# Expert steps reordered by count with 15 half-size blocks, and a context feed-forward moved between them

### What is the reference?

```python
def expert_block(args):                      # one expert: three 1024x1024 products
    xe, e = args
    gu = xe @ w_gate_up[e] + b_gate_up[e]
    g = jnp.minimum(gu[:, :D_FF], SWIGLU_LIMIT)
    u = jnp.clip(gu[:, D_FF:], -SWIGLU_LIMIT, SWIGLU_LIMIT)
    act = (u + 1.0) * (g * jax.nn.sigmoid(SWIGLU_ALPHA * g))
    return act @ w_down[e] + b_down[e]
...
for l in range(DEPTH_2):                     # DEPTH_2 = 2, D_FF_2 = 4096
    last = l == DEPTH_2 - 1
    modc = jax.nn.silu(c_ctx) @ ada_w[l] + ada_b[l]
    ...
    h2 = modulate(rms_norm_2(x, ffn_pre_g[l]), sh2, sc2)
    x = x + g2 * rms_norm_2(sq_relu_mlp(h2, w_ff1[l], w_ff2[l]), ffn_post_g[l])
    if not last:
        ...
        hc2 = modulate(rms_norm_2(xc, ffn_pre_g[l]), shc2, scc2)
        xc = xc + gc2 * rms_norm_2(sq_relu_mlp(hc2, w_ff1[l], w_ff2[l]), ffn_post_g[l])
```

### What was edited?

Experts (all but number 0) are sorted by how many tokens they have. The less busy half goes to the even places 2 to 30 ("narrow"), with blocks of 32 slots: four 32-column groups of TensorE take 256 output columns each. The busiest is still last with 128. VectorE makes the order, the permuted slot tables and the row bases. The heavy steps gain 32 of the context feed-forward (16 for each of its two matrices) and 8 of modulation sums, now 90, in up to three or four places of an expert step. The first later layer's feed-forward then has 256 columns, as the last layer's, and the last layer's first products are made in two halves of 128 tokens.

```diff
+SLIM = CAP // 2
+NARROW = LASTB // 2
+def narrow(e):
+    return 0 < e < LASTB and e % 2 == 0
...
-SUMS_IN = (1, 2, 4, 5, 6, 8, 9, 10)
-FOLD_AT = {12: 3}
+FOLD_AT = {2: 3}
...
-LATE = 16
+LATE = 24
...
-         + [("wo", i) for i in range(4)])
-PLACES = ("A", "l1", "B", "l2", "l3")
+         + [(w, "conv", i) for i in range(4) for w in ("gate", "out")] + [("mod", i) for i in range(8)]
+         + [("wo", i) for i in range(4)]
+         + [(w, 4 * g + i) for g in range(4) for w in ("ff1", "ff2") for i in range(4)])
+PLACES = ("l0", "A", "l1", "A2", "B", "l2", "B2", "l3")
+HEAVY_PLACES = ("A", "A2", "B", "B2")
+def heavy_places(e):
+    if e == START:
+        return ("B",)
+    return HEAVY_PLACES if narrow(e) else ("A", "A2", "B")
+def weight(e):
+    return 5 if narrow(e) else 4
...
+                if kind == "mod":
                     for k in range(KD):
-                        if kind in ("gv", "qkv", "wo"):
+                        ins = mm(ps[64 * (k % 2):64 * (k % 2) + 64, b, 0:SEQ], condb[:, k, :], w[:, k, :], start=(k < 2), stop=(k >= KD - 2))
+                for j in range(0 if kind == "mod" else 2):
+                    for k in range(KD):
...
+            def slim_product(tag, e, k, bank, src, ci, start):
+                w = expert_chunk(e, ci, k % 2 == 0)
+                for m in range(4):
+                    i = mm(ps[fourth(m), bank, 0:256], src[:, k % 2, fourth(k // 2)], w[:, 2 * (k % 2) + m // 2, 256 * (m % 2):256 * (m % 2) + 256],
+                           start=start, stop=(k == KD - 1))
+                return i
...
-            def busiest():
-                V.max(most, counts[:, 1:NE]).then_inc(*mark("vector_steps"))
...
+            def arrange():
+                STT(keys, counts, float(NE), iotae, ALU.mult, ALU.add).then_inc(*mark("vector_steps"))
+                TT_(grid, across(keys), down(keys), ALU.is_lt).then_inc(*mark("vector_steps"))
+                V.tensor_reduce(rank, grid, AX, ALU.add).then_inc(*mark("vector_steps"))
...
+                TT_(grid, across(posn), down(iotae), ALU.is_equal).then_inc(*mark("vector_steps"))
...
+                picked(ordered, iotae)
+                V.tensor_copy(order[:, 0:NE], ordered).then_inc(*mark("vector_steps"))
+                V.tensor_copy(flag[:, 0:1], stat("over")).then_inc(*mark("vector_steps", "flag"))
+                for t in range(TT):
+                    picked(slotp[:, :, t], slot[:, 0:NE, t])
+                picked(onehotp, onehot[:, 0:NE])
...
-                nf = 2 * TT if l == 0 else TT
+                nf = TT
...
+                if l:
+                    parts(CH["cg", l], (L, "cg"), "h", "xn")
+                for g in range(1 if l else 0, 4):
...
-                if l == 0:
-                    turned_rows((L, "h2", 0), (L, "xn2"), TT, 2 * TT)
...
-                    n = N if l == 0 else P
+                    n = P
```

More of the change, by code:

```diff
@@ L144, in _place @@
     place, done, n = {}, {}, 0
-    first = START * len(PLACES) + 2
-    heavy = list(HEAVY)
+    first = START * len(PLACES)
+    heavy = [s for s in HEAVY if s[0] != "mod"]
+    side = [s for s in HEAVY if s[0] == "mod"]
+    place_heavy = []
+    slots = sum(len(heavy_places(e)) * weight(e) for e in range(START, NBLK))
+    passed = 0
     for pos in range(first, (NBLK + 8) * len(PLACES)):
@@ L151, in _place @@
         ready = lambda s: all(done.get(d, now) <= now - (14 if s == ("mu",) else 2) for d in after.get(s, []))
[L152 to L157, removed]
+        if w in HEAVY_PLACES:
+            if w not in heavy_places(e):
+                continue
+            passed += weight(e)
+            quota = -(-passed * len(HEAVY) // (slots - 6))
+            if len(place_heavy) < quota:
+                for line in (heavy, side):
+                    if line and ready(line[0]):
+                        place[e, w] = line.pop(0)
+                        place_heavy.append(place[e, w])
+                        done[place[e, w]] = now
+                        break
         else:
@@ L164, in _place @@
                     break
-    assert not heavy and not light, (heavy, light)
+    assert not heavy and not side and not light, (heavy, side, light)
+    HEAVY[:] = place_heavy
+    assert all(e < LASTB for (e, w), step in place.items() if step[0] in ("ff1", "h2")), place
     return place
@@ L198, in _plan @@
         for ci in range(CPE):
-            for w in "AB" if ci == 8 else "":
+            for w in HEAVY_PLACES if ci == 8 else ():
                 if (e, w) in PLACE:
@@ L204, in _plan @@
     for e in range(NBLK, NBLK + 8):
-        for w in "AB":
+        for w in HEAVY_PLACES:
             if (e, w) in PLACE:
@@ L482, in build @@
         counts = v(B1 + 13717, NE)
-        most = v(B1 + 13749, 8)
+        slotp = v(B1 + 13157, NE, TT)
+        posn = v(B1 + 13397, NE)
+        caps = v(B1 + 13429, NE)
+        onehotp = v(B1 + 13717, NE)
+        grid = v(12800, NE, NE)
+        grid2 = v(7168, NE, NE)
+        small = v(13824, 8, NE)
+        at_part = v(7168, TT, TOPK, NE)
         came = [v(at_, D) for at_ in (25088, 26112, 18880, 19904)]
@@ L917, in context_heavy @@
                 key = ("C",) + step
-                b = claim("context_second" if second else "context", key)
+                b = claim("context_second" if second and HEAVY.index(step) % 2 else "context", key)
                 if step == ("cg", 0):
@@ L999, in work @@
                         totals_begin(e)
-                    if step and place in "AB":
-                        context_heavy(step, place == "B" and e < STORED)
+                    if step and place in HEAVY_PLACES:
+                        context_heavy(step, e < STORED)
                     elif step:
@@ L1019, in half, with fourth, slim_project, slim_biases @@
                 return slice(CAP * h, CAP * h + CAP)
+            def fourth(m):
+                return slice(SLIM * m, SLIM * m + SLIM)
+            def slim_product(tag, e, k, bank, src, ci, start):
[4 more added lines that the diff above has]
+                return i
+            def slim_project(tag, e, name, bank, first):
+                for k in range(KD):
+                    i = slim_product(tag, e, k, bank, xT, first + k // 2, False)
+                    if k % 2:
+                        i.then_inc(*mark("weights_used", (tag, "chunk", first + k // 2), *([(tag, name)] if k == KD - 1 else [])))
+            def slim_biases(tag, before):
+                pe.wait_ge(*before("row"))
+                for bank, n in ((GATE, 0), (UP, 2)):
+                    for m in range(4):
+                        r = slice(NE * (n + m // 2), NE * (n + m // 2) + NE)
+                        i = mm(ps[fourth(m), bank, 0:256], pickrow[r, 0:SLIM], bgu[r, 256 * (m % 2):256 * (m % 2) + 256], start=True, stop=False)
+                i.then_inc(*mark("biases_added", (tag, "bias")))
             def project(tag, e, name, bank, first):
@@ L1067, in turn_rows @@
                     pe.wait_ge(*at((tag, "xe")))
-                for c in range(4):
+                for c in range(2 if narrow(n) else 4):
                     i = nc.tensor.transpose(ps[:, TURN, c * P:(c + 1) * P], xes[n % 2][:, c * P:(c + 1) * P], ident)
@@ L1116, in wide_block @@
                 work("l2")
+                work("B2")
                 pe.wait_ge(*at((tag, "actT")))
@@ L1144, in expert @@
                     pe.wait_ge(*before("y"))
-                biases(tag, before)
-                project(tag, e, "gate", GATE, 0)
+                slim = sums and narrow(e)
+                if slim:
+                    slim_biases(tag, before)
+                    slim_project(tag, e, "gate", GATE, 0)
+                else:
+                    biases(tag, before)
+                    project(tag, e, "gate", GATE, 0)
                 if e:
@@ L1163, in expert @@
                 turn_rows(tag, e + 1 if sums else 0)
+                work("l0")
                 work("A")
                 work("l1")
+                work("A2")
                 if weighed:
@@ L1184, in expert @@
                 work("l2")
+                work("B2")
                 pe.wait_ge(*at((tag, "actT")))
-                for k in range(KD):
+                for k in range(KD if slim else 0):
+                    i = slim_product(tag, e, k, APART, actT, 8 + k // 2, k == 0)
+                    if k % 2:
+                        i.then_inc(*mark("weights_used", (tag, "chunk", 8 + k // 2)))
+                for k in range(0 if slim else KD):
                     w = expert_chunk(e, 8 + k // 2, k % 2 == 0)
@@ L1362, in _ @@
                     later_sums(REST // MODG)
[L1364 to L1377, removed]
                 def mixed(t, g):
@@ L1767, in exchanged @@
                 dve.wait_ge(*last("vector_steps"))
-                TT_(temp, each(busy), last_.to_broadcast([P, n, NE]), ALU.mult).then_inc(*mark("vector_steps"))
+            limits, bases = small[:, 6, :], small[:, 7, :]
+            def arrange():
```

(118 more changed lines are left out.)

367 lines of the change are left out of this document (189 added, 178 removed), and 3 rows, old and new, of the table after.

### What does the profiler show before the change?

How to read it: one execution, slowest core, us unless ns; L and a number is a source line. 1 busy time by engine, 2 the same in 40 slices (tenths; PEclk the granted TensorE clock), 3 DMA queues, 4 the chain that set the end, 5 groups by cost and what they waited for, 6 DMA issues and landing times.

```text
span 2910.3 us, 34525 instructions
## 1 busy us (share of the span) xinstructions
PE 2800.7 (96%) x13162; PEld 1888.5 (65%) x13162; DVE 1467.8 (50%) x3147; ACT 485.7 (17%) x979; POOL 112.3 (4%) x149
## 2 busy tenths in 40 slices
PE   4989999999999999999999999999999999999998
PEld 3555455555555554554587668688888867576897
DVE  6764111444442121111368965567664789755666
ACT  1222100122211010000012041120110120411211
POOL 0000000000000000000100002000000000021000
PEclk9979999999999999999999999999999999999999
DMA  8567999999999999999954314343331644145442
GB/s 345 218 246 276 374 415 411 410 407 401 404 402 403 407 375 421 415 410 413 370 191 168 145 59 172 139 145 116 116 116 58 235 176 147 50 159 195 167 174 87
DMA packets 109667, 752.35 MB, mean 259 GB/s; under 512 B 13024, under 2 KB 13408, under 8 KB 22464
## 3 DMA queue, kind: packets, MB, share of 16 engines
q1 hardware_dynamic: 92736, 682.66, 59.0%
q0 software_dynamic: 9696, 52.72, 4.9%
q10 hardware_dynamic: 7072, 14.76, 1.3%
HBM read 739.84 MB, written 10.24 MB: 258 GB/s over the span
## 4 chain that ended last, share of the span: by engine, by line
PE 86%; DVE 9%; DMA 2%; issue 1%; ACT 1%; POOL 0%; DVEq 0%; SPq 0%; ACTq 0%; POOLq 0%
PE ps L701 16%; PE ps L1026 14%; PE ps L1422 9%; PE ps L1428 9%; PE ps L935 8%; PE ps L1189 8%; PE ps L713 5%; PE ps L931 3%; PE ps L1386 2%; DVE area L2338 2%; PE ps L1374 1%; PE ps L733 1%; DMA ring<-stream 1%; PE ps L762 1%; PE ps L1036 1%
## 5 line engine op out<-in xcount | busy, mean ns | idle before, releaser
L701 PE MATMUL ps<-area,ring 128*128 128x256 f32 x2432 | 534.0, 382 | 1.4 <-ACT area L3053 1.1
L701 PEld LDWEIGHTS ps<-area,ring 128*128 128x128 f32 x2432 | 465.7, 192 | 67.8 <-ACT area L3053 1.5
L1026 PE MATMUL ps<-ring,area 128*64 128x512 f32 x1784 | 395.5, 595 | 3.4 <-DMA ring<-stream 3.4
L1026 PEld LDWEIGHTS ps<-ring,area 128*64 128x64 f32 x1784 | 125.2, 137 | 268.5 <-issue 257.4
L935 PE MATMUL ps<-area,ring 128*128 128x256 f32 x1024 | 226.5, 379 | 0.0
L935 PEld LDWEIGHTS ps<-area,ring 128*128 128x128 f32 x1024 | 192.1, 190 | 24.9
L1189 PE MATMUL ps<-ring,area 128*64 128x512 f32 x872 | 196.3, 599 | 4.3 <-ACT area L2966 4.3
L2338 DVE SCALAR_TENSOR_TENSOR area<-area,cols 128x256 f32<-128x256 f32 x480 | 198.8, 478 | 1.1
L713 PE MATMUL ps<-ring,area 128*128 128x512 f32 x448 | 194.8, 595 | 0.0
L1422 PE MATMUL ps<-ring,area 128*128 128x256 f32 x768 | 173.0, 379 | 0.0
L1422 PEld LDWEIGHTS ps<-ring,area 128*128 128x128 f32 x768 | 145.7, 190 | 19.7
(11 more groups left out here) (412 smaller groups left out, 3010.0 us busy)
## 6 DMA issues: line engine op xcount, KB each, us to landing
ring<-stream SPq DMA_DIRECT2D x584, 1024.0 KB, 9.3
area<-stream SPq DMA_DIRECT2D x42, 1024.0 KB
area<-shared_modulation POOLq DMA_DIRECT2D x32, 1024.0 KB, 6.8
area<-modulation SPq DMA_DIRECT2D x16, 1536.0 KB, 6.5
expert_rows<-area ACTq DMA_DIRECT2D x62, 128.0 KB, 7.2
area<-stream POOLq DMA_DIRECT2D x4, 1024.0 KB, 15.0
area<-gain_rows POOLq DMA_DIRECT2D x5, 512.0 KB, 4.0
x<-x_tiles ACTq DMA_DIRECT2D x1, 1024.0 KB, 12.6
```

The costliest lines, as they stand in the source:

```text
L701: i = mm(ps[:, b, 0:n], w[:, k % 4, j * P:(j + 1) * P], rhs(k), start=(k == 0), stop=(k == 4 * kgs - 1))
L1026: i = mm(ps[half(h), bank, :], xT[:, k % 4, half(k // 4)], w[:, 2 * (k % 2) + h, :], start=False, stop=(k == KD - 1))
```

### How long did it take before?

| what | value |
|---|---|
| time, median of 3 | 2906.67 us (2904.83 to 2907.99) |
| the profiled execution | span 2910.3 us |
| PE (TensorE matmul) busy | 2800.7 us, 96% of the span |
| DVE (VectorE) busy | 1467.8 us, 50% |
| chain that ended last | PE 86%, DVE 9%, DMA 2% |
| moved by DMA | 752.35 MB, mean 259 GB/s |
| idle of PE ended by ring chunks at the expert products (L1026) | 3.4 us |
| PE idle before the first expert's bias (L1036, at 280.06 us) | 3.60 us, ended by VectorE |
| VectorE's exchange of expert places, L1785 to L1774 | 272.68 to 279.78 us |
| one VectorE operation on 128x1024 (L2570) | 1.22 us |
| 302 to 1468 us, the expert steps | summed from the windows: about 466 MB |

### What happened to the run time?

The kernel now needs 2.1% more time.

The kernel with the change takes 2968.59 us (median; 2961.93 to 2971.29), the kernel before 2905.75 us beside it. The ratio is 1.0214, with a 95% interval of 1.0199 to 1.0228: 62.8 us slower, where 87 us less had been forecast.

The account below looks back on a forecast made before the run. The prediction took TensorE to set the time wherever the change acts, with DMA also full between the experts. It summed 2907 - 195 (later layers) + 98 (experts) + 10 (start) = 2820 us, between 2796 and 2858.

Parts of the forecast that it names:

- Between the experts: plus 98 us: Expert stretch: TensorE's added work, plus 84 us, and DMA's added bytes, 96 us, both full, so a little over the larger.
- The rival named as strongest: Expert stretch: chunks, row gathers and uneven steps hold the stream to about 370 GB/s, plus 199 us; slower had chance 0.04.
- Fifteen narrow blocks save 156 us, if the four column groups run side by side: Expert products: each narrow block saves half of 20.8 us of TensorE's time, 156 us in all.
- The later layers: minus 195 us: First later layer: feed-forward with 256 instead of 512 columns saves 192 us, the context rows' transposes ahead 3 more.
- Start: plus 10 us: Before the experts: ordering puts eleven VectorE operations of 1.22 us where 7 us stood, while TensorE waits; plus 10 us.

### Why was the prediction wrong?

**The main cause.** Sending 15 experts through half-size blocks halved the time of their products but not their weights. From a full expert's down product to the next narrow expert's up product, TensorE now wants 12 chunks of 1.05 MB in 14 us, while the stream brings one in 2.5 us and the ring holds eight. A full ring would just bridge this, but it is not full there, as the full expert's first two products took eight chunks shortly before: in one stretch of 53 us from a narrow expert's down product to the next narrow expert's up product, TensorE began 26 chunks, and DMA moved about 20 though it ran at its full share for the last 45 of the 53 us. Then come up to four context steps that use one chunk in 7 us each, in which the ring fills and DMA nearly stands (its share fell to 0.23). TensorE waited 46 us for chunks in the narrow products, where in the kernel before it waited 3 us for them in all the expert products, and its clock fell behind the waits of ten of the fifteen narrow experts. With a quarter of the bytes for the narrow up products, the kernel took 2885.6 instead of 2968.6 us: 83 us for the burst with all that hangs on it. Between the experts 41 us of this were idle time and 42 us lost clock. With all bytes kept, and one context step moved between the two products, it took 2913.6 us: 55 of the 83.

**"Between the experts: plus 98 us" was the step that failed.** It measured plus 234.5 us. I added up TensorE's work (plus 84) and DMA's bytes (plus 96), and took a little over the larger, as both were full on the average. But the larger of two sums over 1200 us is reached only if the demand is even enough for the ring to bridge. In the kernel before it was: every expert took 14 us for its first eight chunks, and DMA moved 397 to 413 GB/s in each of seven windows, 137 or 140 us long, from 363 to 1340 us. There the demand swung from one chunk in 1.75 us to one in 7 us; the change made it one in 0.9 us at its fastest. The way to see it beforehand was there, as an estimate: at 408 GB/s a chunk takes 2.6 us. The down product of one expert and the gate and up products of the next took 21 us, in which a full ring and the stream offer 8 and 8 chunks for the 12 that are wanted. With a narrow block it is 14 us, and they offer 8 and 5: a margin of one chunk where there were four, and that only if the ring is full when the burst begins.

**The rival named as strongest, 370 GB/s and 2921 us, was nearer than the forecast.** It said that the stream as a whole is slower between the experts, and the stretch did run at 360 GB/s. The rate was lower in the mean because DMA stood nearly still at the end of the context steps, and not because it had become slow: while TensorE waited it moved 415 to 431 GB/s. The Trainium skill, in "DMA: Bandwidth & Descriptors", section Bandwidth, has 425 GB/s for a large transfer on one core alone, and this trace agrees.

**"Fifteen narrow blocks save 156 us, if the four column groups run side by side" was right.** They do: eight instructions of 256 columns each pass in 0.45 us. With all blocks full and nothing else undone, TensorE was busy 155 us longer than with narrow blocks that were fed, but the kernel took only 48 us longer than the changed one: 108 of the 156 us were given back in waits and clock.

**That a wait also costs clock was not in the sum.** Between the experts 69 us of clock were lost, against 3 us in the kernel before; after waits of 0.40 and 2.08 us a heavy step took 8.61 instead of 7.07 us. Of the 69 us, 42 went with the burst. Some 13 more stand in the last 40 us of the stretch, behind waits of 16 and 10 us that are not for chunks, and they stayed in all three kernels that were tried. The Trainium skill, in "TensorE: Matmul & The Clock Gate", section HAM oscillation, tells of a kernel in which each wait for the next tile sent TensorE back to its slower level. By that rule a chunk wait costs more than itself; this trace agrees in the mean, with about as much again, but not for each wait. Behind 4.1 us of waits between 449 and 457 us the clock stayed at 1.00, and so it did from 725 to 745 us, where seven waits of 0.5 to 0.7 us (4.1 us in all) stand between products of 1.94 us.

**What remains of the miss was read from the traces, not tried alone.** With the burst gone the stretch is still 1339.5 us, 53 above the forecast of 1286. In it TensorE is idle before the last scatter for 16.6 us and before the later layers' first transposes for 9.8 us, where it was 0.9 and 0.7 us before. In the changed kernel's timeline VectorE does the context's second residual (1684.3 to 1689.3 us) between the sum of expert rows and the operation that TensorE waits for, and TensorE has one context step in the last expert's block and behind it where it had three. A further 9.3 us stand before the first convolution output product, placed right behind its normalisation. As an estimate, the three waits, 34 us more than before, and the 13 us of clock lost behind the two at the end make 47 of the 53 us.

```profile
1684.28 1.28 DVE L2133 SCALAR_TENSOR_TENSOR area<-area,stats 128x1024 f32<-128x1024 f32 x1
1685.60 1.23 DVE L2135 TENSOR_TENSOR area<-area 128x1024 f32<-128x1024 f32 x1
1686.74 1.28 DVE L2133 SCALAR_TENSOR_TENSOR area<-area,stats 128x1024 f32<-128x1024 f32 x1
1688.06 1.23 DVE L2135 TENSOR_TENSOR area<-area 128x1024 f32<-128x1024 f32 x1
1689.32 1.29 DVE L2285 TENSOR_TENSOR area<-ps,area 128x512 f32<-128x512 f32 x2
...
1690.15 5.37 PE L1236 MATMUL ps<-area 128*128 128x512 f32 x8 [16.13 <-DVE area L2285]
```

**"The later layers: minus 195 us" was right.** They measured minus 190.7 us. The last layer's feed-forward had been the same code with the same 256 columns, so its measured duration could be taken as it stood.

**"Start: plus 10 us" came out about right.** TensorE waits 13.7 us for the order of experts where it waited 3.6 us; the stretch began 6 to 10 us later in the four profiles. The terms given for it, eleven VectorE operations of 1.22 us in place of 7 us, come to 6 us and not to 10; the small operations between the eleven were not in them.

### What carries over to other kernels?

Where weights are streamed and both TensorE and DMA are nearly full, a sum over the whole stretch is a lower bound: lay the demand out chunk by chunk over the reach of the buffers, and look for the shortest time in which a ring's worth is used up. Halving a product's compute without its bytes makes a burst. Work that needs few bytes belongs between the parts of such a burst, not behind it. Waits that are left can cost clock as well: here, with the clock lost behind them, they cost about twice their length in the mean, while waits of 0.5 to 0.7 us with products of 1.94 us between them cost no clock.

### What was unexpected in the hardware?

One and the same step can look twice as dear when the clock beside it is not read. A modulation step is eight products (sixteen instructions) of 64 stationary and 256 moving columns, turn about in the two halves of the array. In the changed kernel the first two took 3.41 and 3.23 us, the other six 1.95 us each. The timeline of PE, and the windows of two of them:

```profile
311.58 3.41 PE L989 MATMUL ps<-ring,area 128*64 128x256 f32 x16
...
715.47 1.95 PE L989 MATMUL ps<-ring,area 128*64 128x256 f32 x16
```

```profile
311.58:315.00 3.42, 3.42 (x18) 1.79 (x18) 0.50 (x2) 0.60 (x1) 0.00 (x0) 0.56 0.76 307
...
715.47:717.40 1.93, 1.93 (x18) 1.11 (x17) 1.65 (x4) 0.00 (x0) 0.00 (x0) 1.00 1.07 446
```

The slow ones ran at a granted clock of 0.56 and 0.59, mostly at the lower level of 1.2 GHz, and the others at 1.00. At the full clock an instruction of this form takes 122 ns, against 221 ns for one with 128 stationary columns (7.07 us for 32), so the two halves did overlap, and at that clock eight steps take about 16 us, where 14 had been forecast. Between the experts of the kernel before, DMA moved 397 to 413 GB/s for nearly 1000 us on end beside a TensorE that was hardly ever idle.
